# Conditioning's second half in two quarters, weight tiles of two units, and the bias rows stored from another queue

## The diff under test

The second half of the conditioning is done in two quarters of 512 channels, 8 tiles each. A tile of it holds two w_ada channel rows by a quarter of shift and scale, in two loads of 512 KB. The last eight tiles go partly to other buffers. The second halves of the first four units are replaced by four passes, each of four channels of two units: units (0,1) with the third quarter of the input channels, (2,3) with the third, (0,1) with the fourth, (2,3) with the fourth. The third of these goes channel by channel. VectorE makes the lo part of eight halves. The x load of the second half is split in two. The bias rows lie in other buffers, and their store is issued by the scalar engine's queue.

```diff
-DVE_LO = EARLY + 3
-TURNED_AT = {(2, 4): 8, (2, 6): 9, (3, 0): 10, (3, 2): 11, (3, 3): 12, (3, 4): 13, (3, 5): 14, (3, 6): 15}
-PRO_AT = [[(1, 3, 6), (1, 3, 5, 7), (1, 3, 5, 7), (1, 2, 4, 5, 7)], [()] * EARLY]
-EARLY_TURN = ((3, 7, 4), (3, 7, 4))
+DVE_LO = EARLY_N
+KQ = KT // 4
+PAIRS = ((0, 1), (2, 3))
+PRO_ENDS = (KT, KT + 8, KT + 16)
+TURNED_AT = {(2, 2): 8, (2, 4): 9, (2, 5): 10, (2, 7): 11, (4, 1): 12, (4, 3): 13, (4, 5): 14, (4, 7): 15}
+PRO_AT = ((0, 1, 3, 6), (2, 5), (0, 3, 7), (0, 3, 7), (2, 6), (0, 3))
+SUMS_AT = {(2, 6): 1, (5, 6): 2}
+EARLY_TURN = ((3, 7, 4), (3, 7))
-FIRST_ADA_AT = (0, 0, 8, 9, 10, 11, 12, 13, 15, 16, 21, 21, 23, 23, 24, 24)
+FIRST_ADA_AT = (0, 0, 10, 10, 10, 11, 12, 13, 15, 16, 21, 21, 23, 23, 24, 24)
...
+def pair_of(n):
+    return PAIRS[n % 2], 2 + (n - EARLY) // 2
...
-        brow = ada_acc[0:HEADS, :, :]...
+        brow = work[0:HEADS, 18:20, :]...
+        counts = work[0:HEADS, 4, :]
...
-            RAW_AT = {9: 0, 15: 1, 18: 2, 22: 3, 27: 4}
+            RAW_AT = {9: 0, 15: 1, 18: 2, 22: 3, 26: 4, 29: 5, 31: 6}
...
-                if a == 22:
-                    x_load(1)
+                if a in (22, 28):
+                    x_load(KH + KQ * (a // 28), KH + KQ * (a // 28 + 1))
...
+                else:
+                    quarter, k = a // 8, 2 * (a % 8)
+                    w = slice(quarter * D // 4, (quarter + 1) * D // 4)
+                    for i in range(2):
+                        sp.dma_start(pro_half(a, i)..., w_ada_v[0, k + i, :, 0:2 * D]...[:, :, w])
...
                 if l == 0:
-                    raw_load(0, 0, DVE_LO - 2)
-                    sp.wait_ge(bias_row.sem, 1)
-                    sp.dma_start(bias_rows_d, brow[:, 0, :]...).then_inc(bias_io.sem, 16)
-                    lru_loads(0)
-                    sp.wait_ge(bias_io.sem, 16)
-                    bias_loads(0)
+                    raw_load(0, 0, EARLY_N - 1)
                     for place, at_half in enumerate(FIRST_ADA_AT):
                         if at_half == 0:
                             ada_loads(0, place)
+                    raw_load(0, 0, EARLY_N)
+                    lru_loads(0)
+                    raw_load(0, 0, EARLY_N + 1)
+                    sp.wait_ge(bias_io.sem, 16)
+                    sp.wait_ge(pro_used.sem, PRO_TILES)
+                    bias_loads(0)
...
+                    if first:                      # scalar engine
+                        angles()
+                        act.wait_ge(bias_row.sem, 1)
+                        act.dma_start(bias_rows_d, brow...).then_inc(bias_io.sem, 16)
+                        act.wait_ge(x_kept.sem, KH)
+                        for k in range(KH + KQ, KT):
+                            modulate(k)
...
                         for n in range(EARLY_N):
-                            if n == EARLY:
-                                two_units()
-                            elif n != EARLY + 1:
-                                early_pass(n, PRO_AT[n // EARLY][n % EARLY])
+                            if n < EARLY:
+                                early_pass(n, PRO_AT[n])
+                            elif n == EARLY_N - 2:
+                                newest_pair(n)
+                            else:
+                                early_pair(n, PRO_AT[n] if n < len(PRO_AT) else ())
...
                 def second_half():                 # VectorE
-                    first_lo(EARLY)
-                    conditioning(1)
-                    for k in range(KH, KT):
+                    first_lo(EARLY + 2)
+                    conditioning(2)
+                    for k in range(KH + KQ, KT):
                         modulated(k)
-                        if k == KH + 2:
-                            first_lo(EARLY + 1)
                     all_modulated()
-                    first_lo(EARLY + 2)
+                    first_lo(EARLY + 3)
...
                     conditioning(0)
                     for k in range(KH):
                         modulated(k)
-                    for n in range(NHL, NHL + 2):
+                    for n in range(NHL, EARLY):
+                        first_lo(n)
+                    conditioning(1)
+                    for k in range(KH, KH + KQ):
+                        modulated(k)
+                    for n in range(EARLY, EARLY + 2):
                         first_lo(n)
```

More of the change, by code:

```diff
@@ L67 @@
 EARLY_N = 2 * EARLY
-DVE_LO = EARLY + 3
-TURNED_AT = {(2, 4): 8, (2, 6): 9, (3, 0): 10, (3, 2): 11, (3, 3): 12, (3, 4): 13, (3, 5): 14, (3, 6): 15}
-PRO_AT = [[(1, 3, 6), (1, 3, 5, 7), (1, 3, 5, 7), (1, 2, 4, 5, 7)], [()] * EARLY]
-EARLY_TURN = ((3, 7, 4), (3, 7, 4))
+DVE_LO = EARLY_N
+KQ = KT // 4
+EXTRA_RAW = [sum(n % NRAW == i for n in range(EARLY, EARLY_N)) for i in range(NRAW)]
+PAIRS = ((0, 1), (2, 3))
[4 more added lines that the diff above has]
+EARLY_TURN = ((3, 7, 4), (3, 7))
 REPLICAS = 24
@@ L99, in half_unit @@
 def half_unit(n, first=False):
-    if first and n < EARLY_N:
-        return n % EARLY, n // EARLY
+    if first and n < EARLY:
+        return n, 0
     return n // 2, n % 2
+def pair_of(n):
+    return PAIRS[n % 2], 2 + (n - EARLY) // 2
 def unit_end(u, first=False):
-    return EARLY + u if first and u < EARLY else 2 * u + 1
+    return EARLY + 2 + u // 2 if first and u < EARLY else 2 * u + 1
 DRIVE = (((2, 0), (3, 0)), ((4, 1), (7, 0)), ((2, 1), (3, 1)), ((4, 2), (7, 2)))
@@ L251, in trunk @@
         hf = work[:, 16:18, :]
-        brow = ada_acc[0:HEADS, :, :].rearrange("p a b -> p (a b)")[:, 0:1280].rearrange("p (a b) -> p a b", a=2)
+        brow = work[0:HEADS, 18:20, :].rearrange("p a b -> p (a b)")[:, 0:640]
+        counts = work[0:HEADS, 4, :]
         rows = [late[:, 2 * l, P * l:P * l + 2 * P].rearrange("p (a b) -> p a b", a=2) for l in range(DEPTH)]
@@ L260, in trunk, with pro_half @@
         pro_ring = [pro[:, i, :] for i in range(PRO_RING)]
+        pro_last = [[late[:, 2 * i:2 * i + 2, :].rearrange("p a b -> p (a b)") for i in range(2)], None, None,
+                    [bias_t[:, :, :].rearrange("p a b -> p (a b)"), ada_acc[:, 0:2, :].rearrange("p a b -> p (a b)")]]
+        def pro_half(a, i):
+            if a >= PRO_ENDS[1] and pro_last[a % PRO_RING]:
+                return pro_last[a % PRO_RING][i]
+            return pro_ring[a % PRO_RING][:, 2 * S * i:2 * S * (i + 1)]
         c_row, cond_rep = work[0:KT, 0, 0:P], work[:, 1, :].rearrange("p (k r) -> p k r", k=KT)
@@ L306, in trunk @@
             s, n = Layer(), f"_{l}"
-            s.raw_in = [signal(f"raw_in{i}" + n, HALF // NRAW * 16) for i in range(NRAW)]
+            s.raw_in = [signal(f"raw_in{i}" + n, HALF // NRAW * 16, 0 if l else 16 * EXTRA_RAW[i]) for i in range(NRAW)]
             s.hi_done = signal("hi_done" + n, HALF)
@@ L400, in raw_load @@
                 sp.wait_ge(s.raw_used.sem, s.raw_used.at(n + 1 - NRAW, step))
+                if l == 0 and step == 0 and EARLY <= n < EARLY_N:
+                    units, quarter = pair_of(n)
+                    for i in range(2):
+                        at = COLUMN[UNITS[units[i]]] * BR
+                        sp.dma_start(raw[:, n % NRAW, S * i:S * (i + 1)].rearrange("p (k n) -> p k n", k=KQ),
+                                     w_in_v[0, :, KQ * quarter:KQ * (quarter + 1), at:at + P]).then_inc(s.raw_in[n % NRAW].sem, 16)
+                    return
                 sp.dma_start(raw[:, n % NRAW, :].rearrange("p (k n) -> p k n", k=KH),
@@ L416, in s5_loads, with x_load @@
                     sp.dma_start(s5_raw[:, 2 + i, :], src[step * P:(step + 1) * P, :]).then_inc(s.s5_in.sem, 16)
-            RAW_AT = {9: 0, 15: 1, 18: 2, 22: 3, 27: 4}
-            def x_load(half):
-                w = slice(half * D // 2, (half + 1) * D // 2)
+            RAW_AT = {9: 0, 15: 1, 18: 2, 22: 3, 26: 4, 29: 5, 31: 6}
+            def x_load(a, b):
+                w = slice(P * a, P * b)
                 sp.dma_start(z[:, :, w], x_v[:, :, w]).then_inc(x_io.sem, 16)
             for a in range(PRO_TILES):
-                half, k = a // KT, a % KT
                 if a == 6:
-                    x_load(0)
+                    x_load(0, KH)
                 if a == 17:
                     s5_loads(0, 0)
-                if a == 22:
-                    x_load(1)
+                if a in (22, 28):
+                    x_load(KH + KQ * (a // 28), KH + KQ * (a // 28 + 1))
                 if a in RAW_AT:
@@ L436, in _ @@
                     sp.wait_ge(pro_used.sem, a - PRO_RING + 1)
[L437 to L440, removed]
+                if a < KT:
+                    sp.dma_start(pro_ring[a % PRO_RING].rearrange("p (i n) -> p i n", i=2),
+                                 w_ada_v[0, a, :, 0:2 * D].rearrange("p (i n) -> p i n", i=2)[:, :, 0:D // 2])\
+                        .then_inc(pro_in[a % PRO_RING].sem, 16)
+                else:
+                    quarter, k = a // 8, 2 * (a % 8)
+                    w = slice(quarter * D // 4, (quarter + 1) * D // 4)
```

(207 more changed lines are left out.)

24 lines of the change are left out of this document (12 added, 12 removed).

## What the kernel has to compute

```python
cond = silu(c)
for l in range(2):
    ada = cond @ w_ada[l] + b_ada[l]                 # w_ada: 2048 x 6144
    shift, scale, gate = split(ada, 3)
    h = x * (1 + scale) + shift
    proj = h @ w_in[l]                               # w_in: 2048 x 6144
    pa, pb, pc, pd = split(proj, [2048, 4096, 5120])
    y = concat(branch_a(pa), attention(pb, rel_bias), rglru(pc), s5(pd)) @ w_out[l]
    x = layer_norm(ALPHA * x + (1 + gate) * y)
```

## Where the time went without the edit

| | |
|---|---|
| median of 3 executions | 1695.08 us (1692.77 to 1696.25) |
| profiled execution, its own time | 1694.41 us |
| span in the profile | 1692.6 us |
| mean granted TensorE clock | 0.989 |
| TensorE busy | 1636.2 us (97%) |
| VectorE busy | 1172.4 us (69%) |
| ScalarE busy | 759.2 us (45%) |
| DMA, mean over the span | 220 GB/s |
| conditioning tiles, issue to landing | 9.6 us, 32 loads of 1024 KB |

### Profiler output for the unedited kernel

One profiled execution on the slowest core, in us unless ns is written; L12 is line 12 of the kernel. 1 busy time (PEld: TensorE's weight loads), 2 busy tenths in 40 slices (PEclk: granted clock), 3 DMA queues, 4 the chain that ended last, 5 costly groups with the idle time before them and its releaser, 6 DMA issues.

```text
span 1692.6 us, 22915 instructions
## 1 busy us (share of the span) xinstructions
PE 1636.2 (97%) x7708; PEld 1266.6 (75%) x7708; DVE 1172.4 (69%) x2335; ACT 759.2 (45%) x994; POOL 177.5 (10%) x242
## 2 busy tenths in 40 slices
PE   5799999999999999999999999999999999999996
PEld 0347777778777777788887777777877777778885
DVE  1438976985796598668867884687388468753758
ACT  1336535554654455521127554654555465442212
POOL 2001111111111111000000111111111111100000
PEclk9899999999999999999999999999999999999998
DMA  9999899999999998878748888888988888776524
GB/s 364 358 310 229 215 225 267 221 206 239 242 226 233 246 221 199 212 275 269 236 144 212 204 199 193 207 202 205 220 204 198 190 208 201 189 185 242 180 99 113
DMA packets 316866, 372.01 MB, mean 220 GB/s; under 512 B 30536, under 2 KB 227488, under 8 KB 314080
## 3 DMA queue, kind: packets, MB, share of 16 engines
q1 hardware_dynamic: 288608, 270.57, 49.8%
q0 software_dynamic: 27504, 100.15, 33.4%
q10 hardware_dynamic: 656, 0.17, 0.0%
HBM read 263.89 MB, written 10.99 MB: 162 GB/s over the span
## 4 chain that ended last, share of the span: by engine, by line
PE 81%; DVE 9%; DMA 6%; issue 2%; ACT 1%; SPq 0%; DVEq 0%; ACTq 0%
PE bank L1332 19%; PE bank L1285 17%; PE bank L1295 17%; PE bank L1286 17%; DMA pro<-in_w_ada 3%; DVE work L1671 3%; DMA w_lo<-raw 1%; PE bank L1196 1%; DVE y_t L1679 1%; PE bank L1222 1%; PE bank L974 1%; PE bank L1210 1%; DVE ada_acc L1679 1%; PE bank L1161 1%; PE bank L1170 1%
## 5 line engine op out<-in xcount | busy, mean ns | idle before, releaser
L1285 PE MATMUL bank<-op,w_hi 128*128 128x512 f32 x1456 | 579.3, 398 | 0.0
L1286 PE MATMUL bank<-op,w_hi 128*128 128x512 f32 x1456 | 568.1, 390 | 0.0
L702 ACT ACTIVATE w_hi<-raw 128x1024 fp32r<-128x1024 f32 x187 | 198.2, 1060 | 430.5 <-PE bank L1286 256.7
L1295 PE MATMUL bank<-op,w_lo 128*128 128x512 f32 x1456 | 360.2, 389 | 0.6 <-DMA w_lo<-raw 0.5
L1285 PEld LDWEIGHTS bank<-op,w_hi 128*128 128x128 f32 x1456 | 273.4, 188 | 76.6 <-issue 18.8
L1295 PEld LDWEIGHTS bank<-op,w_lo 128*128 128x128 f32 x1456 | 272.9, 188 | 58.8 <-DMA w_lo<-raw 2.1
L1286 PEld LDWEIGHTS bank<-op,w_hi 128*128 128x128 f32 x1456 | 273.5, 188 | 56.8 <-issue 1.9
L631 POOL DMA_DIRECT2D w_lo<-raw x187 | 163.4, 874 | 1312.7 <-ACT w_lo L707 1105.7
L1332 PE MATMUL bank<-w_hi,op 128*128 128x512 f32 x960 | 232.6, 393 | 2.1 <-ACT op L906 2.1
L707 ACT ACTIVATE w_lo<-raw 128x1024 fp32r<-128x1024 f32 x185 | 195.2, 1055 | 85.9 <-PE bank L1295 84.8
L1679 DVE SCALAR_TENSOR_TENSOR ada_acc<-ada_in,cond,ada_acc 128x512 f32<-128x512 f32 x225 | 169.1, 751 | 74.5 <-DMA ada_in<-in_w_ada 55.3
(11 more groups left out here) (258 smaller groups left out, 1496.6 us busy)
## 6 DMA issues: line engine op xcount, KB each, us to landing
raw<-in_w_in SPq DMA_DIRECT2D x192, 512.0 KB, 4.8
w_lo<-raw POOLq DMA_DIRECT2D x187, 512.0 KB, 5.4
ada_in<-in_w_ada SPq DMA_DIRECT2D x256, 256.0 KB, 4.8
pro<-in_w_ada SPq DMA_DIRECT2D x32, 1024.0 KB, 9.6
raw<-in_w_out SPq DMA_DIRECT2D x64, 512.0 KB, 4.4
y_t<-in_x SPq DMA_DIRECT2D x2, 2048.0 KB, 12.8
bias_t<-bias_rows_scratch SPq DMA_DIRECT2D x16, 256.0 KB, 6.0
y_t<-in_x SPq DMA_DIRECT2D x4, 1024.0 KB, 8.1
```

Of the source, the lines that this page charges most:

```text
L702: act.activation(w_hi[:, n % NHL, :], raw[:, n % NRAW, :], ACT.Copy).then_inc(s.hi_done.sem, 1)
L1285: pe.matmul(o, w_hi[:, n % NHL, w], op_hi[k], start=k == 0, stop=False)
L1286: mm = pe.matmul(o, w_hi[:, n % NHL, w], op_lo[k], start=False, stop=False)
L1295: mm = pe.matmul(o, w_lo[:, n % NHL, w], op_hi[k], start=False, stop=k == KT - 1)
```

## Measured

The kernel needs nearly the same time, 0.36% more.

| | before | changed |
|---|---|---|
| median | 1694.38 us (1692.77 to 1698.58, 8 runs) | 1701.01 us (1699.62 to 1702.99, 8 runs) |
| ratio to before | | 1.0036, 95% interval 1.0027 to 1.0046 |
| span in the profile | 1692.6 us | 1701.0 us |
| TensorE / VectorE busy | 1636.2 / 1172.4 us | 1637.8 / 1176.1 us |
| mean granted TensorE clock | 0.989 | 0.985 |

The change made the kernel slower by 6.6 us, where 3.5 us less was forecast. The spans of the two profiled executions differ by 8.4 us; the timed difference is the smaller one. TensorE's work is the same to within 2 us and VectorE's to within 4 us, so time was lost in waits and to the clock.

The account below looks back on a forecast made before the run. TensorE was taken to bound the stretch only in part, with VectorE on the same path. Shorter tile waits and earlier VectorE work, less TensorE's returned lead, summed to 3.5 us: 1695.1 - 3.5 = 1691.6 us, range 1685.5 to 1698.0.

Parts of the forecast that it names:

- The conditioning tiles' wait: TensorE, 56 to 240 us: most of its 5.8 us wait for conditioning tiles, in two pieces, would go.
- The bias rows' store: In the chain before VectorE's branch work: the 12.23 us store would no longer hold the weight loads (6.50 us behind it).
- VectorE's branch work 2 to 4 us sooner, and its gain of 3.5 us: VectorE's branch work, after its weight rest at 131.38 us, would begin 2 to 4 us sooner; the sum is 3.5 us.
- The way to slower: Store lands near 130 us, bias tables 6 us later; conditioning loads starve VectorE around 140 us: 1699 us; slower 0.19.
- TensorE then waits for VectorE and gives its lead back: From VectorE's branch work on, TensorE waits for VectorE, 1.8 us now, and gives back its lead, about 6 us after six passes.

## Looking back

### Why the prediction was wrong

**The main cause.** The change made the kernel slower by 6.6 us because it also moved the loads of two conditioning tiles, which VectorE sums between its branch pieces, behind the eleventh weight load in SyncE's queue. The second of them was issued 1.9 us later than before and took 7.25 us to land in place of 2.9 us. VectorE's program has its pieces in a fixed order, so it stopped for these tiles for 6.3 us (3.92 and 2.39) and began its S5 work 3.8 us later than before. With these two loads issued earlier and nothing else changed, the kernel took 1693.66 us, 7.35 us less than the changed kernel and the same as the kernel before (ratio 1.0000, 0.9988 to 1.0012). With only the table that places these loads put into the kernel before, it took 1708.04 us, 12.8 us more.

**How 3.8 us became 6.6 us.** TensorE, ahead of VectorE, waited 2.8 us at the turn of the attention values and 4.2 us at the third of the four groups of score matmuls. It then ran at the lower of its two clock levels for some 4 us. The third and the last scores, with one pass of matmuls between them, in the changed kernel:

```profile
181.53 1.65 PE L1272 MATMUL bank<-work 64*128 64x192 f32 x8 [4.17 <-DVE soft L1637]
...
190.23 1.13 PE L1272 MATMUL bank<-work 64*128 64x256 f32 x8
```

and the same two in the kernel before:

```profile
177.77 0.92 PE L1196 MATMUL bank<-work 64*128 64x192 f32 x8 [0.47 <-DVE soft L1559]
184.86 1.13 PE L1196 MATMUL bank<-work 64*128 64x256 f32 x8 [0.49 <-DVE soft L1559]
```

The third scores are 3.8 us late, as VectorE was. The last are 5.4 us late: from the one to the other took 8.7 us in place of 7.1. TensorE's waits for VectorE, 2.8 and 4.2 us, do not add to the loss beside that, as they gave back the 2.9 us by which it was ahead of the kernel before at the first scores. From 229 to 249 us the delay grew to 6.5 us, with a TensorE wait of 1.4 us for the lo part of a weight in place of 0.3 us. Some 1.4 us more of the profiled spans' difference lie between 250 and 700 us, in small pieces that no run here takes apart.

**The conditioning tiles' wait: right.** It was forecast that most of TensorE's wait of 5.8 us would go; 3.5 us went. TensorE finished its first six passes near 124.5 us, where it had been 131.7: about 7 us ahead, against 6 forecast. So the waits for the tiles gave only half of the lead. In the same stretch the clock granted from 87 to 105 us was 1.00 in place of 0.85, a gain that the prediction did not have; no run takes the two apart.

**The bias rows' store: right.** Issued at 115.8 us from the scalar engine's queue, it no longer held the weight loads. VectorE's wait of 3.15 us for the rounded (hi) part of a weight was gone.

**VectorE's branch work 2 to 4 us sooner, and its gain of 3.5 us: the step that failed.** The first piece did begin 2.4 us sooner. But the sum counted only VectorE's own work and the weight loads, and put at nothing VectorE's wait for the further conditioning tiles (`ada_in`) that it sums a few pieces later, though the diff shows that their table changed. That wait was 6.3 us, and the S5 work behind it began 3.8 us later, not sooner.

**The way to slower: its end came, its route did not.** The prediction did name regrouped conditioning loads that starve VectorE around 140 us, with 1699 us, but gave "slower" a chance of only 0.19. It had them held up by a late store and late bias tables. In the trace the tables left at 130.56 us, right behind a weight load and without a wait for the store. The loads were late because they stood behind the next weight load. It also counted 4 us of new waits beyond the gain; 10.0 us came and 3.5 us went.

**TensorE then waits for VectorE and gives its lead back: right.** With the two loads issued earlier VectorE began its S5 work 1.7 us sooner than before, and the last scores followed 1.5 us sooner; the profiled span is 0.6 us shorter, and the timed difference cannot be told from zero (the interval is 0.12%, or 2.0 us, to either side). With four further loads moved behind the twelfth weight load as well, TensorE was 7.6 us ahead at the first scores and 0.7 us at the last, and the kernel took 1695.62 us, again the same as before (ratio 1.0003). So even with the two loads in place the restructuring was worth less than the 3.5 us forecast.

### What to carry to other kernels

When a diff moves loads in a queue, follow each one to the instruction that consumes it, and price the consumer's stop as issue + landing - the time at which the consumer would be ready. Take the landing time from a load with the same traffic beside it: here the issue moved by 1.9 us and the landing by 4.4 us. This was one line of a table, and it outweighed everything else in the change.

An engine that is nearly full beside another at 93% busy in the same stretch may be one of a pair: a lead of one alone is lost in waits for the other. In the kernel with TensorE 7.6 us ahead VectorE was 2.9 us ahead, and even of these 2.9 us the slower clock behind TensorE's 4.2 us wait left 0.7 us.

### What the runs showed of the hardware

TensorE's clock is lower behind a wait of a few microseconds. In the changed kernel matmuls behind the wait of 4.17 us started 0.43 us apart until 186 us, and 0.23 us apart from then on: the levels of 1.2 and 2.4 GHz.

```profile
183.70 0.63 PE L1364 MATMUL bank<-op,w_hi 128*128 128x512 f32 x1
184.13 0.63 PE L1363 MATMUL bank<-op,w_hi 128*128 128x512 f32 x1
184.55 0.63 PE L1364 MATMUL bank<-op,w_hi 128*128 128x512 f32 x1
...
187.19 0.39 PE L1364 MATMUL bank<-op,w_hi 128*128 128x512 f32 x1
187.42 0.39 PE L1363 MATMUL bank<-op,w_hi 128*128 128x512 f32 x1
187.65 0.39 PE L1364 MATMUL bank<-op,w_hi 128*128 128x512 f32 x1
```

The mean granted clock from 180 to 190 us was 0.69, against 1.00 before. In the kernel with only the two loads issued earlier, waits of 0.66 and 0.51 us left it at 1.00 from 170 to 185 us. In the kernel with the four further loads moved as well, a wait of 4.17 us took it to 0.77 in the same stretch. The Trainium skill, page "TensorE: Matmul & The Clock Gate", section "Wait — 56ns, not 53.3ns?", has 426.7 ns from start to start for 512 columns at the lower level and 215.7 ns at the higher. The trace agrees at the lower level, and is at about 228 ns at the higher in this stretch, where the measurement decides.

The same loads took longer with more beside them. The two 256 KB conditioning loads landed in 2.9 us in the kernel before. In the changed kernel, right behind a 512 KB weight load and with a weight rest's DMA issued at 135.63 us, they took 4.7 and 7.25 us. One DMA of 512 KB for a weight rest took 9.1 us in the kernel with only the two loads issued earlier; four `ada_in` loads were issued from 0.4 us ahead of it to 2.4 us behind it, a weight load 0.85 us ahead and a second such DMA 4.0 us behind. The median over the whole kernel before is 5.4 us.
